# Second mixture of experts: the closing sum moves into the own blocks as gather, add and scatter

## What was changed

The own blocks no longer store to `ye`. Before a block's result is ready, GpSimd gathers the current rows of `out` of its tokens into `y`; DVE adds the weighted banks to `y` as it empties them; GpSimd scatters `y` back to `out` and waits for it before the next gather, since a token can be in both blocks. Blank slots point past the end and are skipped. `out` starts as the residual sum (formerly `x4`). The former combine runs inside the overflow function (`experts2_over`), so only if there are overflow blocks. `route2` makes two more tables, `to_row` and `slot_w`, and clears one block of `ye` in place of 16.

```diff
@@ route2
-                for b in range(NOVER):
-                    sp.dma_start(ye_over[b * P:(b + 1) * P, :], zero[:, :]).then_inc(s["cleared_ye"], 16)
-                sp.wait_ge(s["cleared_ye"], 16 * NOVER)
+                sp.dma_start(ye_zero[:, :], zero[:, :]).then_inc(s["cleared_ye"], 16)
+                sp.wait_ge(s["cleared_ye"], 16)
...
+                pe.wait_ge(s["weighed"], 1)
+                for j in range(2 * NT):
+                    last = nc.tensor.matmul(bank[4][:, 0:E2], at_row[:, j, :], weighed_block[:, j, :], start=(j == 0), stop=(j == 2 * NT - 1))
+                last.then_inc(s["weights_mm"], 1)
...
+                step(V.tensor_scalar(spare[:, :], bank[7][:, 0:E2], 0.5, float(2 * T), ALU.is_lt, ALU.mult))
+                V.scalar_tensor_tensor(to_row[:, :], bank[7][:, 0:E2], -1.0, spare[:, :], ALU.add, ALU.add).then_inc(s["counted"], 1)
+                dve.wait_ge(s["weights_mm"], 1)
+                V.tensor_copy(slot_w[:, :], bank[4][:, 0:E2]).then_inc(s["counted"], 1)
...
@@ experts2_own
-                def store(e):
-                    sp.wait_ge(s["y_ready"], 2 * e + 2)
-                    sp.dma_start(ye[e * P:(e + 1) * P, :], y[:, :]).then_inc(s["stored"], 16)
-
...
             @block.gpsimd
             def _(pool):
-                for e in range(1, E2):
+                def gather_tokens(e):
                     pool.wait_ge(s["x_tr"], 2 * e)
                     pool.indirect_dma_start(out=xs[:, :], out_offset=None, in_=h[:, :],
                                             in_offset=bass.IndirectOffsetOnAxis(ap=idx[:, e:e + 1], axis=0)).then_inc(gathered, 16)
+
+                def gather_sums(e):
+                    pool.indirect_dma_start(out=y[:, :], out_offset=None, in_=out[:, :],
+                                            in_offset=bass.IndirectOffsetOnAxis(ap=to_row[:, e:e + 1], axis=0),
+                                            bounds_check=T - 1, oob_is_err=False).then_inc(sums_in, 16)
+
+                def scatter_sums(e):
+                    pool.wait_ge(s["y_ready"], 2 * e + 2)
+                    pool.indirect_dma_start(out=out[:, :], out_offset=bass.IndirectOffsetOnAxis(ap=to_row[:, e:e + 1], axis=0),
+                                            in_=y[:, :], in_offset=None, bounds_check=T - 1, oob_is_err=False).then_inc(sums_out, 16)
+                    pool.wait_ge(sums_out, 16 * (e + 1))
+
+                nc.gpsimd.memset(y[:, :], 0.0).then_inc(s["y_blank"], 1)
+                pool.wait_ge(s["y_blank"], 1)
+                gather_sums(0)
+                gather_tokens(1)
+                for e in range(E2):
+                    if e + 2 < E2:
+                        gather_tokens(e + 2)
+                    scatter_sums(e)
+                    if e + 1 < E2:
+                        gather_sums(e + 1)
                 pool.wait_ge(gathered, 16 * E2)
...
                 def result(e):
-                    if e:
-                        dve.wait_ge(s["stored"], 16 * e)
+                    dve.wait_ge(sums_in, 16 * (e + 1))
                     dve.wait_ge(s["piece_mm"], down(e, 1) + 1)
                     for c in range(2):
-                        nc.vector.tensor_copy(y[:, c * BANK:(c + 1) * BANK], y_bank[c][:, :]).then_inc(s["y_ready"], 1)
+                        half = y[:, c * BANK:(c + 1) * BANK]
+                        nc.vector.scalar_tensor_tensor(half, y_bank[c][:, :], slot_w[:, e:e + 1], half, ALU.mult, ALU.add)\
+                            .then_inc(s["y_ready"], 1)
...
@@ second
-            experts2_own(nc, bank, cst, h4, x["w_gate_up_2"][0], x["w_down_2"][0], ye, idx, blocks_in, ahead2, xs, hi, lo)
-        experts2(nc, bank, "moe2o", cst, h4, x["w_gate_up_2"][0], x["w_down_2"][0], ye, idx, E2, NOVER, blocks_in, E2, eid)
-        combine2(nc, x4, ye, dest, weight, out, rows_in, out_stored)
+            experts2_own(nc, bank, cst, h4, x["w_gate_up_2"][0], x["w_down_2"][0], out[0], idx, to_row, slot_w, blocks_in, sums_in, sums_out,
+                         ahead2, xs, hi, lo)
+        experts2_over(nc, bank, cst, h4, x["w_gate_up_2"][0], x["w_down_2"][0], ye, idx, blocks_in, eid, out[0], dest, weight, rows_in,
+                      out_stored)
```

More of the change, by code:

```diff
@@ L55, in fill @@
     return out, at
-CONST, CW = fill(0, [("ident", 128), ("pair", 128), ("pairx", 128), ("ones", 128), ("lower", 128), ("rev", 128),
+CONST, CW = fill(0, [("ident", 128), ("pairx", 128), ("ones", 128), ("lower", 128), ("rev", 128),
                      ("axrot", 128), ("idc", 64),
@@ L4250, with route2 @@
 SLOTS = (E2 + NOVER) * P
-def route2(nc, bank, cst, tok, hT, router, ye_over, dest, weight, eid, idx, ahead, xs, hi, lo, w_gate_up, h, gathered):
+def route2(nc, bank, cst, tok, hT, router, ye_zero, dest, weight, eid, idx, to_row, slot_w, ahead, xs, hi, lo, w_gate_up, h, gathered):
     G, W = GROUPS, GROUPS + E2
@@ L4265, in route2 @@
         at_row, at_block = st.sb("at_row", [P, 2 * NT, P]), st.sb("at_block", [P, 2 * NT, NB])
+        weighed_block = st.sb("weighed_block", [P, 2 * NT, E2])
+        tok1 = st.sb("tok1", [P, NT])
         bl = st.sb("bl", [P, 3, 2 * NT])
@@ L4281, in route2 @@
         df = st.sb("df", [P, 2, NT])
+        od = st.sb("od", [P, 2 * NT])
+        spare = st.sb("spare", [P, E2])
         ef = st.sb("ef", [P, NOVER + 1])
@@ L4284, in route2 @@
         names = ("l_mm", "l_ev", "tr", "chain", "g_sub", "g_exp", "e_sub", "e_exp", "sums", "r_mm", "zeroed", "cleared_ye",
-                 "placed", "slots_mm", "counted", "listed", "top", "rest")
+                 "placed", "slots_mm", "weighed", "weights_mm", "counted", "listed", "top", "rest")
         s = {n: st.sem(n) for n in names}
@@ L4362, in _ @@
                 V = nc.vector
+                step(V.tensor_scalar(tok1[:, :], tok, 1.0, None, ALU.add))
                 dve.wait_ge(s["tr"], 1)
@@ L4443, in _ @@
                 for k in range(2):
-                    step(V.tensor_tensor(at_block[:, k * NT:(k + 1) * NT, :], at_block[:, k * NT:(k + 1) * NT, :], over(tok, NB), ALU.mult))
+                    step(V.tensor_tensor(at_block[:, k * NT:(k + 1) * NT, :], at_block[:, k * NT:(k + 1) * NT, :], over(tok1[:, :], NB), ALU.mult))
                 V.tensor_tensor(at_row[:, :, :], iota128.unsqueeze(1).to_broadcast([P, 2 * NT, P]),
                                 bl[:, 2, :].unsqueeze(2).to_broadcast([P, 2 * NT, P]), ALU.is_equal).then_inc(s["placed"], 1)
-                step(V.tensor_copy(dest[:, :], places))
+                V.scalar_tensor_tensor(weighed_block[:, :, :], at_block[:, :, 0:E2], 0.5,
+                                       weight[:, :].unsqueeze(2).to_broadcast([P, 2 * NT, E2]), ALU.is_gt, ALU.mult).then_inc(s["weighed"], 1)
+                step(V.tensor_scalar(od[:, :], places, -float(SLOTS), None, ALU.add))
+                step(V.scalar_tensor_tensor(od[:, :], places, float(E2 * P) - 0.5, od[:, :], ALU.is_gt, ALU.mult))
+                step(V.tensor_scalar(dest[:, :], od[:, :], float(NOVER * P), None, ALU.add))
                 step(V.tensor_tensor(ob[:, :, :], cn[:, 1, :].unsqueeze(1).to_broadcast([P, NOVER, E2]),
@@ L4458, in _, with experts2_over @@
                 dve.wait_ge(s["slots_mm"], 1)
-                V.tensor_copy(idx[:, 0:NB], bank[7][:, 0:NB]).then_inc(s["listed"], 1)
-                V.tensor_copy(idx[:, NB:NB + 1], bank[7][:, 0:1]).then_inc(s["counted"], 1)
-def experts2(nc, bank, name, cst, h, w_gate_up, w_down, ye, idx, first, blocks, gathered, before, eid=None):
+                V.tensor_scalar(idx[:, 0:NB], bank[7][:, 0:NB], -1.0, 0.0, ALU.add, ALU.max).then_inc(s["listed"], 1)
+                V.tensor_scalar(idx[:, NB:NB + 1], bank[7][:, 0:1], -1.0, 0.0, ALU.add, ALU.max).then_inc(s["counted"], 1)
+                step(V.tensor_scalar(spare[:, :], bank[7][:, 0:E2], 0.5, float(2 * T), ALU.is_lt, ALU.mult))
+                V.scalar_tensor_tensor(to_row[:, :], bank[7][:, 0:E2], -1.0, spare[:, :], ALU.add, ALU.add).then_inc(s["counted"], 1)
+                dve.wait_ge(s["weights_mm"], 1)
+                V.tensor_copy(slot_w[:, :], bank[4][:, 0:E2]).then_inc(s["counted"], 1)
+def experts2_over(nc, bank, cst, h, w_gate_up, w_down, ye, idx, gathered, eid, out, dest, weight, rows_in, out_stored):
     LB = 2
-    with Stage(nc, name) as st:
+    R = 4
+    first, blocks, before = E2, NOVER, E2
+    with Stage(nc, "moe2o") as st:
         w = st.sb("w", [P, LB, 3, 8 * BANK])
@@ L4475, in experts2 @@
         y = st.sb("y", [P, LB, D])
+        xt, g = st.sb("out_rows", [P, R, D]), st.sb("g", [P, R, 2, D])
+        out_in = [st.sem(f"out_in{i}") for i in range(R)]
+        added, done = st.sem("added"), st.sem("done")
         names = ("turns", "cur_ready", "x_in", "x_tr", "xT_ev", "gu_mm", "sg_ready", "hid_ready", "h_tr", "hT_ev", "y_mm", "y_ready")
@@ L4492, in expert @@
         def expert(sp, b):
-            return b if eid is None else sp.value_load(eid[0:1, ds(b, 1)], min_val=0, max_val=E2 - 1)
```

(56 more changed lines are left out.)

## The computation

```python
def hierarchical_moe(h, w_group, b_group, w_router, b_router, w_gate_up, w_down):
    ...
    weight = ew.reshape(-1)
    order = jnp.argsort(expert_id)
    ...
    buf_tok = jnp.full((p_rows,), n, jnp.int32).at[dest].set(token_id[order])
    buf_w = jnp.zeros((p_rows,), jnp.float32).at[dest].set(weight[order])
    ...
    def expert_block(args):
        xb, e = args
        gu = xb @ w_gate_up[e]
        return (jax.nn.silu(gu[:, :EXPERT_FF]) * gu[:, EXPERT_FF:]) @ w_down[e]

    ys = lax.map(expert_block, (xs, blk_e)).reshape(p_rows, d)
    out = jnp.zeros((n + 1, d), ys.dtype).at[buf_tok].add(ys * buf_w[:, None].astype(ys.dtype))
    return out[:n].reshape(bsz, s, d)
...
        x = x + hierarchical_moe(rms_norm_2(x, norm_ffn[layer]), w_group[layer], b_group[layer],
                                 w_router[layer], b_router[layer], w_gate_up[layer], w_down[layer])
```

## The kernel as it stood

| what | value |
|---|---|
| time, median of 3 | 4500.95 us |
| span of the profiled execution | 4506.4 us |
| 4000 to 4440 us (own blocks): PE, DVE, ACT, POOL busy | 438.22, 410.68, 322.92, 55.04 us |
| same: granted clock, DMA share, GB/s | 1.00, 0.97, 395 |
| 4440 to 4460 us (end of the own blocks): PE busy, granted clock | 7.28 us, 0.71 |
| 4460 to 4506 us (combine): PE, DVE, POOL busy, DMA share | 0.00, 20.45, 16.22 us, 0.93 |

### Profiler output for the unedited kernel

One profiled execution on the slowest core, in us unless ns is written; L12 is line 12 of the kernel. 1 busy time (PEld: TensorE's weight loads), 2 busy tenths in 40 slices (PEclk: granted clock), 3 DMA queues, 4 the chain that ended last, 5 costly groups with the idle time before them and its releaser, 6 DMA issues. The chain is left out here.

```text
span 4506.4 us, 74367 instructions
## 1 busy us (share of the span) xinstructions
PE 3913.5 (87%) x30460; PEld 3144.2 (70%) x30460; DVE 2711.2 (60%) x3945; ACT 2062.4 (46%) x3488; POOL 454.3 (10%) x357
## 2 busy tenths in 40 slices
PE   6999877869897688999959888899989987799994
PEld 4888654448887466888848666677768775688883
DVE  4231255566666558999961378555542445799995
ACT  4111023545554335777751245455542343577772
POOL 0000012211001200111100044000000000011111
PEclk8999877889999789999979999999999998899997
DMA  5442312552223448999952323322223305899996
GB/s 212 139 155 84 121 52 66 177 172 76 78 77 118 137 173 307 400 396 396 389 213 84 104 87 115 120 71 73 68 89 103 136 10 213 325 412 411 411 410 266
DMA packets 366905, 838.95 MB, mean 186 GB/s; under 512 B 32015, under 2 KB 232143, under 8 KB 316134
## 3 DMA queue, kind: packets, MB, share of 16 engines
q1 hardware_dynamic: 348990, 784.04, 47.2%
q0 software_dynamic: 11520, 41.95, 2.9%
q10 hardware_dynamic: 6056, 8.19, 0.6%
HBM read 673.12 MB, written 160.97 MB: 185 GB/s over the span
## 5 line engine op out<-in xcount | busy, mean ns | idle before, releaser
L4823 DVE TENSOR_TENSOR ahead_lo<-ahead_raw,ahead_hi 128x2048 fp32r<-128x2048 f32 x190 | 423.9, 2285 | 32.5 <-ACT ahead_hi L4776 32.5
L515 PE MATMUL psum<-proj_hi,proj_w 128*128 128x512 f32 (+2 forms) x1440 | 409.8, 370 | 13.1 <-DVE proj_w L557 11.3
L4776 ACT ACTIVATE ahead_hi<-ahead_raw 128x2048 fp32r<-128x2048 f32 x190 | 354.3, 1918 | 39.4 <-PE psum L4735 39.4
L515 PEld LDWEIGHTS psum<-proj_hi,proj_w 128*128 128x128 f32 (+1 forms) x1440 | 259.2, 188 | 66.0 <-DVE proj_w L557 11.6
L515 PE MATMUL psum<-proj_lo,proj_w 128*128 128x512 f32 (+2 forms) x720 | 265.5, 369 | 0.0
L3042 DVE TENSOR_TENSOR moe_lo<-ahead_raw,moe_hi 128x2048 fp32r<-128x2048 f32 x96 | 219.0, 2289 | 23.6 <-ACT moe_hi L2990 23.4
L3042 DVE TENSOR_TENSOR moe_lo<-lT,moe_hi 128x2048 fp32r<-128x2048 f32 x96 | 218.8, 2289 | 21.5 <-ACT moe_hi L2990 21.5
L2990 ACT ACTIVATE moe_hi<-ahead_raw 128x2048 fp32r<-128x2048 f32 x96 | 184.1, 1919 | 70.9 <-PE psum L2943 70.9
L526 DVE COPY proj_out<-psum 128x512 f32<-128x512 f32 (+2 forms) x45 | 28.7, 638 | 310.0 <-PE psum L515 310.0
L2990 ACT ACTIVATE moe_hi<-lT 128x2048 fp32r<-128x2048 f32 x96 | 183.9, 1919 | 65.8 <-PE psum L2943 65.8
L1829 DVE COPY_PREDICATED chunks_X<-chunks_msk,psum 128x128 f32<-128x128 int32 x400 | 107.6, 302 | 143.1 <-PE psum L1579 128.1
(11 more groups left out here) (680 smaller groups left out, 9861.5 us busy)
## 6 DMA issues: line engine op xcount, KB each, us to landing
ahead_raw<-in_w_gate_up SPq DMA_DIRECT2D x128, 1024.0 KB, 9.1
ahead_raw<-in_w_down SPq DMA_DIRECT2D x100, 1024.0 KB, 7.6
lT<-in_w_gate SPq DMA_DIRECT2D x36, 1024.0 KB, 8.9
ahead_raw<-in_w_up SPq DMA_DIRECT2D x32, 1024.0 KB, 9.6
lT<-in_w_up SPq DMA_DIRECT2D x32, 1024.0 KB, 8.9
ahead_raw<-in_w_gate SPq DMA_DIRECT2D x28, 1024.0 KB, 8.3
lT<-in_w_down SPq DMA_DIRECT2D x28, 1024.0 KB, 7.2
chunks_pr<-prim SPq DMA_DIRECT2D x40, 512.0 KB, 4.0
```

Of the source, the lines that this page charges most:

```text
L515: ins = nc.tensor.matmul(bank[e * nch + c][0:width, 0:n], l, r, start=(k == 0 and i == 0), stop=(k == KD - 1 and i == 2))
L4776: nc.scalar.activation(hi[:, n % R], raw(n), ACT.Copy).then_inc(s["hi_ready"], 1)
L4823: nc.vector.tensor_tensor(lo[:, n % R], raw(n), hi[:, n % R], ALU.subtract).then_inc(s["lo_ready"], 1)
```

## On the chip

Change in run time: +9.3%.

| | before | after |
|---|---|---|
| time, median of 4 | 4504.07 us (4497.91 to 4508.35) | 4924.52 us (4921.71 to 4927.09) |
| span of the profiled execution | 4506.4 us | 4920.7 us |
| first token gather of the routing (issue) | 3854.09 us | 3849.42 us |
| own blocks: from there to the end of VectorE's last write of `y` | 599.5 us | 1052.7 us |
| from there to the end of the span | 52.8 us | 18.6 us |

The kernel became slower: the ratio is 1.0934, with a 95% interval of 1.0919 to 1.0950. The spans differ by 414.3 us: the own blocks are 453.2 us longer, the end behind them is 34.2 us shorter, and the part ahead of them ended 4.7 us sooner.

The account below looks back on a forecast made before the run. The prediction took the order on GpSimd, with the token gather behind the scatter's landing, to decide. It summed 4501 - 45 (combine) + 6 (added work) + 345 (stalls of 30 experts) = 4807 us, range 4680 to 4950.

Parts of the forecast that it names:

- the mechanism: GpSimd's order in the own blocks: scatter, wait for landing, issue sums' gather, only then token gather; each expert stalls 9 to 17 us.
- main term: Own blocks: the hold of 11.5 us repeats for the 30 experts whose gather sits behind a scatter, 345 us.
- the stall of an expert: Own blocks: two landings and the issue, 15 to 23 us, against 5.6 us left; stall 9 to 17 us, taken as 11.5.
- the 5.6 us that it found to spare ahead of the next turns: Own blocks, kernel before: result ready at 4405.4 us, next turns of the tokens at 4411.0, so 5.6 us left.
- the discount for blank slots: Own blocks: half of the slots are blank and skipped, so the stall was taken as 11.5 us from 9 to 17.
- the two landings: Own blocks: landings of scatter and token gather, 12 to 20 us together, from 10.2 beside weights and 6.1 in the combine.
- an issue counted at 2.4 us: GpSimd in the own blocks: 2.4 us of issue needed between the scatter's landing and the token gather's landing.
- the slow clock: TensorE in the own blocks: wakes slowly, two matmuls took 1.22 us after 6 us idle; no term in the sum.
- The combine: Behind the own blocks: 45 us from its first gather to the span's end removed, all on the path setting the end.
- 6 us added behind and ahead: Scatter of sums instead of a store at the stage's end, and a few more routing steps: some 6 us together.
- A small reading: Kernel before, GpSimd: it fetched the next tokens 1.6 us after TensorE had turned the last ones.
- Rivals: Experiments' alternatives, own blocks: extra transfers' work, traffic or landing hold the stage; without sums' gather 4700 us or less; no chance given.

## Afterwards

### Why the prediction was right on the mechanism, and too small in its main term

- **Main cause.** In GpSimd's program the change put the next token gather behind the scatter of the sums and behind a wait for that scatter's landing; in the trace it went out only then, 1.3 us behind the gather of the sums, in each of 25 passes. TensorE needs those tokens in the middle of the next pass, so from one expert to the next there is a ring: turn (transpose) the tokens, multiply, add to `y`, scatter, landing, token gather, landing. It takes 33.5 us where an expert took 17.9. With the token gather put one place earlier in GpSimd's program, and nothing else touched, the kernel fell from 4924.5 to 4549.6 us: 375 us of the loss of 420 are that order. This is the mechanism that the prediction named.
- **The step that was mis-sized is the stall of an expert.** The forecast was 11.5 us for each of 30 experts, 345 us; the own blocks became 453 us longer, 15.1 us each. One turn of the ring after the change shows the terms. From a ready result to the next tokens the prediction had about 17.1 us (the 5.6 us that it found to spare ahead of the next turns, and the stall of 11.5); it took 18.9 us: 0.8 us to the scatter's issue and 0.8 us from its landing to the next issue, landings of 8.8 and 7.2 us, and 1.3 us of issue for the sums' gather. From the turns to a ready result it had 12.3 us, as before the change; it took 14.2 us. Together 3.7 us more than forecast, and 11.5 + 3.7 = 15.2.
- **Most of the first 1.8 us is the discount for blank slots.** 1.3 us of it are the two landings, 16.0 us where the forecast left 14.7; the other 0.5 are the hand-overs between engines, which had no term and were only in part covered by an issue counted at 2.4 us that took 1.3. The prediction's own bounds for that path, two landings of 12 to 20 us and 2.4 us of issue, give 14.4 to 22.4 us (it wrote 15 to 23), and the measured 18.9 lies near their middle. It then went below the middle, to 17.1, because half of the slots are skipped. They are: the 51 transfers of sums from 4000 to 4840 us moved 0.26 MB each, by what is left of GpSimd's 26.37 MB after 25 token gathers of 0.52 MB. But the scatter landed in 8.7 us and the gather of the sums, half skipped as well, in 7.4, beside 7.3 for the full gather of tokens.
- **The other 1.9 us are the slow clock, which was seen but had no term in the sum.** After 13 us of idleness the turns took 1.98 us in place of 1.11 and the next two matmuls 1.20 us in place of 0.70, at a granted clock of 0.64 over 6 us, part of it at the lower of the two levels. With matmuls that nothing reads put into the wait, the clock stayed at 1.00 in 16 of 26 passes: from the turns to the result took 12.28 us there, as before the change, where the changed kernel took 14.4 in the mean. Such a pass still takes 31.4 us in the mean, so the clock is not the main cause: it is about 2.1 us an expert, some 64 us in all by this estimate. It goes with the stall: with the token gathers one place earlier, the granted clock from 4000 to 4440 us was 0.97, where the changed kernel had 0.78 in its own blocks.
- **The combine.** The forecast was 45 us gone and 6 us added behind and ahead. What follows VectorE's last write of `y` fell from 52.8 to 18.6 us, by 34 us against 39. The part ahead of the own blocks ended 4.7 us sooner, less than the 14 us by which it varies between runs. A small reading was off without effect: the gather of the kernel before went out 1.6 us after the turns began, 0.3 us after they ended.
- **What the prediction did not price.** Behind the token ring lies a second one, of `y`: scatter, landing, gather of the sums, landing, addition. It was hidden under the first. With the token gathers earlier it sets 20.5 us an expert, and the kernel is still 1.1% slower than before the change. With that ring broken too (two buffers, and the gather reading rows that no scatter writes, so that the sum isn't formed) the kernel took 4484.1 us, 0.45% faster than before. In its profile the end is 34 us shorter and the own blocks are 22 us longer, so the removed combine brings some 12 us net; the rest of the difference lies ahead of the own blocks, where runs of the same program differ by up to 14 us.
- **Rivals.** Leaving out the whole gather of the sums, with the order kept, gave 4886.8 us in one timing: an expert took 32.3 us in place of 33.5, so only the issue of that gather lay in the ring, and not its landing or its bytes. With all extra transfers kept, but nothing waiting for them, the own blocks were 22 us longer than before the change, not 453. So the extra transfers by their traffic explain at most these 22 us; the scatter's landing counts because the token gather stood behind it.

The wait inside the scatter can't simply be dropped, as a token can be in both blocks. The Trainium skill, in "DMA: Bandwidth & Descriptors", section "Two DMAs through the same engine are not ordered", says to make the issuing engine wait on the first DMA's semaphore before it issues the dependent one. This trace shows the price of that wait where it stands in one program with other gathers: 183.0 us in 25 waits of GpSimd, and the 330.3 us in which TensorE stood for tokens behind it.

### What to carry to other kernels

A new wait on an engine that only issues transfers may cost nothing by itself and much through what stands behind it in the same program: list that engine's instructions in their order, and for each ask when it could be issued at the latest. Here the engine was busy 13% of the time and one exchange of two instructions was worth 375 us. When a sum is carried through memory from step to step, add up its ring (write, landing, read, landing, add) and compare it with the time of a step before building it: here 20.5 against 17.9 us.

### What the runs showed of the hardware that was not expected

The issue of the token gather took GpSimd 2.34 to 2.44 us in 28 of 32 cases before the change and 0.97 us after it. Before, VectorE was in the middle of its 128x2048 subtractions (2.29 us each) when it came; the one issued at 4394.73 us was through at 4397.09, 0.8 us after the running subtraction had ended. After the change VectorE stood idle, waiting for the tokens. The scatter, which after the change comes 0.9 us after VectorE has started such subtractions, took 2.25 us there, and 1.00 us at the very end, where no subtraction runs. The Trainium skill, in "SBUF — State Buffer", section "SBUF: two separate sides", says that VectorE and GpSimd share a pair of ports under an exclusive lock, which an operation of VectorE with two inputs in SBUF also takes against a GpSimd operation that reads SBUF. These durations agree with that, but no run here tried it by itself, and the profile's spans on GpSimd are rough.

A scatter lands in 8.7 us beside the weights and in 3.2 us at the end of the own blocks, where no weights are left to load; 1.2 us of that difference is the longer issue (2.25 against 1.00 us). The bytes don't explain the rest: the last gather and scatter of the sums moved 0.61 MB together, and beside the weights such a transfer moved 0.26 MB. So most of a landing beside the weights goes with the other traffic, though no run varied that traffic by itself.
